# Routed experts of a hybrid decoder step: token rows gathered in quarters and transposed by VectorE, with the gate product one turn ahead

**Profile.** One profiled execution on the slowest core, in us unless ns is written; L12 is line 12 of the kernel. 1 busy time (PEld: TensorE's weight loads), 2 busy tenths in 40 slices (PEclk: granted clock), 3 DMA queues, 4 the chain that ended last, 5 costly groups with the idle time before them and its releaser, 6 DMA issues. The chain is left out here.

```text
span 2589.4 us, 41477 instructions
## 1 busy us (share of the span) xinstructions
PE 2394.2 (92%) x14967; PEld 1723.4 (67%) x14967; DVE 809.2 (31%) x2531; ACT 649.9 (25%) x1329; POOL 742.9 (29%) x714
## 2 busy tenths in 40 slices
PE   8999999998778899898899799999999999999898
PEld 6888888877645455444344477878778787887543
DVE  3654545542333443222334511111111111111233
ACT  3333333332132322121212211111111111111265
POOL 0222222223143443335442322223323222332100
PEclk9999999996698999899899899999999999999999
DMA  6000000113478996977761389999999999999421
GB/s 220 14 14 18 18 18 18 10 57 108 155 256 263 304 305 209 372 245 230 228 204 62 127 287 311 303 304 301 305 310 299 304 298 288 299 302 288 131 65 49
DMA packets 339428, 511.35 MB, mean 197 GB/s; under 512 B 38693, under 2 KB 276209, under 8 KB 338372
## 3 DMA queue, kind: packets, MB, share of 16 engines
q1 hardware_dynamic: 280404, 382.41, 44.5%
q0 software_dynamic: 41008, 108.60, 16.3%
q10 hardware_dynamic: 17856, 18.29, 2.2%
HBM read 450.07 MB, written 69.44 MB: 201 GB/s over the span
## 5 line engine op out<-in xcount | busy, mean ns | idle before, releaser
L2843 PE MATMUL p_pG<-p_xT,kept_wg 128*128 128x128 f32 (+5 forms) x2080 | 280.8, 293 | 0.9 <-DVE p_xT L3089 0.9
L2843 PEld LDWEIGHTS p_pG<-p_xT,kept_wg 128*128 128x128 f32 x2080 | 273.2, 191 | 12.3 <-issue 12.3
L2843 PE MATMUL p_pU<-p_xT,kept_wu 128*128 128x128 f32 (+5 forms) x2080 | 279.8, 293 | 0.0
L2843 PEld LDWEIGHTS p_pU<-p_xT,kept_wu 128*128 128x128 f32 x2080 | 273.2, 191 | 0.0
L2851 PE MATMUL p_pY<-kept_wd,p_hT 128*128 128x512 f32 x520 | 239.6, 603 | 0.7 <-DVE p_hT L3115 0.6
L2814 POOL DMA_INDIRECT p_xg<-scratch_n,p_rows x105 | 107.6, 1025 | 439.6 <-DVE p_rows L3094 237.0
L3115 DVE TENSOR_TENSOR p_hT<-p_sg,p_pU 128x384 f32<-128x384 f32 (+4 forms) x65 | 30.5, 469 | 556.3 <-PE p_pU L2843 556.3
L1648 POOL DMA_INDIRECT kept_area<-in_cacheT,at_rows x124 | 118.7, 957 | 251.8 <-PE at_ssS L1858 141.1
L3067 ACT ACTIVATE p_y<-p_pY,p_w_a 128x1024 f32<-128x1024 f32 x65 | 72.5, 1115 | 385.9 <-PE p_pY L2851 385.9
L2820 POOL DMA_INDIRECT scratch_acc<-p_y,p_rows_y x65 | 104.5, 1608 | 214.6 <-issue 164.7
L1648 POOL DMA_INDIRECT kept_area<-in_cache,at_rows x124 | 119.7, 965 | 160.7 <-PE at_ssV L1889 130.5
(11 more groups left out here) (514 smaller groups left out, 3668.1 us busy)
## 6 DMA issues: line engine op xcount, KB each, us to landing
kept_wg<-in_w_gate SPq DMA_DIRECT2D x65, 1024.0 KB, 8.5
kept_wu<-in_w_up SPq DMA_DIRECT2D x65, 1024.0 KB
kept_wd<-in_w_down SPq DMA_DIRECT2D x65, 1024.0 KB, 9.4
kept_area<-in_cacheT SPq DMA_DIRECT2D x326, 160.0 KB, 3.0
kept_area<-in_cache SPq DMA_DIRECT2D x326, 128.0 KB, 3.0
kept_area<-in_cacheT ACTq DMA_DIRECT2D x62, 160.0 KB
kept_area<-in_cache ACTq DMA_DIRECT2D x62, 128.0 KB
kept_area<-in_w_qkv SPq DMA_DIRECT2D x3, 2048.0 KB, 14.9
```

The costliest lines, as they stand in the source:

```text
L2843: i = pe.matmul(ps[:, m, 0:n], w[:, u, k, m * P:(m + 1) * P], xT[:, u, k, 0:n], start=(k == 0), stop=(k == KD - 1))
```

**Starting point.**

| what | value |
|---|---|
| time, median of 3 runs | 2599.23 us |
| profiled execution, its own time | 2591.2 us |
| its span | 2589.4 us |
| TensorE matmul busy | 2394.2 us (92%) |
| TensorE weight load busy | 1723.4 us (67%) |
| VectorE busy | 809.2 us (31%) |
| ScalarE busy | 649.9 us (25%) |
| GpSimd busy | 742.9 us (29%) |
| mean granted TensorE clock | 0.956 |

**Task.**

```python
def swiglu(x, wg, wu, wd):
    return (jax.nn.silu(x @ wg) * (x @ wu)) @ wd          # (n,1024) (1024,256) (1024,256) (256,1024)

def routed_experts(x2, idx, wts, wg, wu, wd):              # rows sorted by expert, in blocks of 128
    ...
    def step(out, args):
        tok, rw, e = args
        xb = xpad[tok]
        yb = swiglu(xb, wg[e], wu[e], wd[e]) * rw[:, None].astype(x2.dtype)
        return out.at[tok].add(yb), None
...
x = rmsnorm(h, g_ffn); idx, w = route(x, w_router, bias)
h = h + routed_experts(x, idx, w, ...) + swiglu(x, w_sh_gate, w_sh_up, w_sh_down)
```

**Change tried.** Each gathered token row is split into four quarters of 1 KB. One indirect DMA now fetches 32 tokens, with quarter q of token r on partition 32q + r; a turn has four such gathers and one or two for its tail. VectorE transposes the gathered tile in blocks of 32 x 32 straight into the tile of transposed rows, so TensorE's transposes and the copies out of PSUM go. To make the blocks come out in the products' order, the stage before writes the features of the normalised rows in a permuted order (four VectorE instructions for one), and loads the router's and the shared expert's weights in the matching order (eight DMAs each for one). The tables of row numbers get entries for the quarters (five more small matmuls). TensorE's order becomes up product, next turn's gate product, down product.

```diff
+QP = 32
+NQP = P // QP
...
+                def turned_rows(dst, src):
+                    for k in range(KD):
+                        sp.dma_start(dst[k % NQP * QP:k % NQP * QP + QP].rearrange("c (q h) n -> c q h n", q=NQP)[:, :, k // NQP],
+                                     src.rearrange("(q c) k n -> k c q n", c=QP)[k]).then_inc(m_w_in, 16)
...
-                        sp.dma_start(w_r[:], d["w_router"]).then_inc(m_w_in, 16)
-                        sp.dma_start(w_sh[:], d["w_sh"]).then_inc(m_w_in, 16)
+                        load_mix(1)
+                        turned_rows(w_r, d["w_router"])
+                        turned_rows(w_sh, d["w_sh"])
...
-                    dve.scalar_tensor_tensor(n2[:, u], hh[:, u], ss[:], g_bc[:], ALU.mult, ALU.mult).then_inc(n_ready, 1)
+                    def quarter(ap, q):
+                        return ap.rearrange("p (k q c) -> p q k c", k=KD, q=NQP)[:, q]
+
+                    for q in range(NQP):
+                        i = dve.scalar_tensor_tensor(n2[:, u, D // NQP * q:D // NQP * (q + 1)].rearrange("p (k c) -> p k c", k=KD),
+                                                     quarter(hh[:, u], q), ss[:], quarter(g_bc[:], q), ALU.mult, ALU.mult)
+                    i.then_inc(n_ready, 1)
...
-        xg = c.sb("p8_xg", [P, 2, 2, D])
+        xg = c.sb("p8_xg", [P, 2, NQP + MAX_TAIL // QP, D // NQP])
...
-        def fetch(pool, u, more, sem):
-
-            for a, n in ((0, P), (1, more)):
-                if n:
-                    pool.indirect_dma_start(xg[0:n, u, a], None, d["n2"].rearrange("t p n -> (t p) n"),
-                                            bass.IndirectOffsetOnAxis(ap=rows[0:n, u, a:a + 1], axis=0),
-                                            bounds_check=NT * P - 1, oob_is_err=False).then_inc(sem, 16)
+        def fetch(pool, u, tail, sem):
+
+            for n in range(NQP + tail // QP):
+                pool.indirect_dma_start(xg[:, u, n], None, d["n2"].rearrange("t p (q n) -> (t p q) n", q=NQP),
+                                        bass.IndirectOffsetOnAxis(ap=rows[:, u, n:n + 1], axis=0),
+                                        bounds_check=NT * P * NQP - 1, oob_is_err=False).then_inc(sem, 16)
...
+        def blocks_turned(dve, u, tail):
+
+            def turned(at, first, n):
+                return dve.transpose(xT[:, u, :, at:at + QP * n].rearrange("p k (g r) -> p g k r", g=n),
+                                     xg[:, u, first:first + n].rearrange("p g (k c) -> p g k c", k=KD))
+
+            i = turned(0, 0, NQP)
+            if tail:
+                i = turned(P, NQP, tail // QP)
             return i
...
+                    pool.wait_ge(xT_ready, t.e + 1)
                     pool.wait_ge(rows_ready, t2.e + 1)
                     pool.sem_inc(issuing, 1)
-                    fetch(pool, t.u, t2.more, x_in[t.u])
+                    fetch(pool, t.u, t2.tail, x_in[t.u])
...
+                def gate(t):
+                    pe.wait_ge(wg_in[t.u], t.r * 16 + 16)
+                    pe.wait_ge(xT_ready, t.e + 1)
                     if is_in(t, -1):
-                        pe.wait_ge(xb_dve, t.tails)
-                    turn_a(pe, t.u).then_inc(turned_a, 1)
...
+                        pe.wait_ge(silu_done, t.e)
+                    hidden(pe, t.u, pG, wg, P + t.more).then_inc(gate_done, 1)
+
+                def up(t):
+                    pe.wait_ge(wu_in[t.u], t.r * 16 + 16)
                     if is_in(t, -1):
                         pe.wait_ge(h_ready, t.e)
...
+                    hidden(pe, t.u, pU, wu, P + t.more).then_inc(up_done, 1)
...
                 def step(t):
-                    if not t.tail:
-                        pT_free(t)
-                    if not t.last and after(t, 1).tail:
-                        turns(after(t, 1))
-                    products(t)
+                    up(t)
+                    if not t.last:
+                        gate(after(t, 1))
+                    down(t)
...
+                def turned(t):
+                    dve.wait_ge(x_in[t.u], t.got + 16 * (NQP + t.tail // QP))
+                    blocks_turned(dve, t.u, t.tail).then_inc(xT_ready, 1)
...
-                    if not t.last and after(t, 1).tail:
+                    if not t.last:
                         if is_in(t, -1):
                             dve.wait_ge(up_done, t.e)
-                        xa(after(t, 1))
+                        turned(after(t, 1))
```

More of the change, by code:

```diff
@@ L54 @@
 FIRST, EARLY = 3, 6
+QP = 32
+NQP = P // QP
 JJ, PCC, KWW = 4, 4, R + PAGE // 2
 CHUNK = JJ * PCC * (KWW + R)
-Turn = namedtuple("Turn", "e g j u r tail more tails moved last is_static")
+Turn = namedtuple("Turn", "e g j u r tail more tails moved got last is_static")
 class Ctx:
@@ L1602, in _ @@
                         sp.wait_ge(turned, N)
-                        sp.dma_start(w_r[:], d["w_router"]).then_inc(m_w_in, 16)
                         sp.wait_ge(o_done, N)
-                        sp.dma_start(w_sh[:], d["w_sh"]).then_inc(m_w_in, 16)
+                        load_mix(1)
+                        turned_rows(w_r, d["w_router"])
+                        turned_rows(w_sh, d["w_sh"])
                         sp.dma_start(w_dn[:], d["w_sh_down"]).then_inc(m_w_in, 16)
-                        load_mix(1)
                 for t in range(NT):
@@ L2001, in route @@
                     if t == 0:
-                        pe.wait_ge(m_w_in, 16 * 3)
+                        pe.wait_ge(m_w_in, 16 * (2 * KD + 1))
                         pe.wait_ge(c_qrT, TP)
@@ L2699, in phase_experts @@
         rowf = c.sb("p8_rowf", [P, 2, E])
-        tt = c.sb("p8_tt", [E, 6 * P])
+        tt = c.sb("p8_tt", [E, 11 * P])
         rows_a = c.sb("p8_rows_a", [P, E + 1], I32)
         w_a = c.sb("p8_w_a", [P, E + 1])
-        rows_b = c.sb("p8_rows_b", [MAX_TAIL, E], I32)
+        rows_q = c.sb("p8_rows_q", [P, NQP + MAX_TAIL // QP, E + 1], I32)
+        quarter = c.sb("p8_quarter", [P, 1])
+        idx_q = c.sb("p8_idx_q", [P, NQP, 2], I32)
+        over_q = c.sb("p8_over_q", [P, NQP, 2], I32)
         part_rows = {64: c.sb("p8_half_rows", [P, E], I32), 32: c.sb("p8_quarter_rows", [P, E], I32)}
         w_b = {64: c.sb("p8_w_64", [P, E]), 32: c.sb("p8_w_32", [P, E])}
-        rows = c.sb("p8_rows", [P, 2, 2], I32)
+        rows = c.sb("p8_rows", [P, 2, NQP + MAX_TAIL // QP], I32)
         rows_y = c.sb("p8_rows_y", [P, 2, 2], I32)
@@ L2723, in phase_experts @@
         pTp = pU[:].rearrange("p m n -> p (m n)")
-        def pTb(b):
-            return pT[:].rearrange("p k n -> p (k n)")[:, 0:KD * b].rearrange("p (k n) -> p k n", k=KD)
         idx_in = s.sem("p8_idx_in")
@@ L2737, in phase_experts @@
         tables_ready = s.sem("p8_tables_ready")
[L2738 to L2742, removed]
+        xT_ready = s.sem("p8_xT_ready")
         gate_done = s.sem("p8_gate_done")
@@ L2762, in phase_experts @@
         f_x_in = s.sem("p8f_x_in")
-        f_turned = s.sem("p8f_turned")
+        f_at = s.sem("p8f_at")
         f_x_out = s.sem("p8f_x_out")
@@ L2778, in turn_at @@
             moved = [32 if b else 16 for b in TAILS]
+            got = [16 * (NQP + b // QP) for b in TAILS]
             return Turn(e=e, g=g, j=j, u=u, r=g * (n // 2) + j // 2, tail=0 if over else TAILS[j], more=0 if over else MORE_ROWS[j],
@@ L2781, in turn_at @@
                         moved=g * sum(moved[u::2]) + sum(moved[u:j:2]),
+                        got=g * sum(got[u::2]) + sum(got[u:j:2]),
                         last=over, is_static=isinstance(g, int))
@@ L2885, in _ @@
                 sp.dma_start(idx_over[:], by_expert[over_e, bass.ds(over_at, P)]).then_inc(over_in, 16)
+                for q in range(NQP):
+                    sp.dma_start(over_q[QP * q:QP * q + QP], by_expert[over_e, bass.ds(over_at, P)]
+                                 .rearrange("(g r) two -> r g two", r=QP)).then_inc(over_in, 16)
                 def step(t):
@@ L2911, in _ @@
                     pool.wait_ge(rows_ready, e + 1)
-                    fetch(pool, e, MORE_ROWS[e], x_in[e])
+                    fetch(pool, e, TAILS[e], x_in[e])
                 def gather(t, t2):
[L2915 to L2918, removed]
+                    pool.wait_ge(xT_ready, t.e + 1)
                     pool.wait_ge(rows_ready, t2.e + 1)
                     pool.sem_inc(issuing, 1)
-                    fetch(pool, t.u, t2.more, x_in[t.u])
+                    fetch(pool, t.u, t2.tail, x_in[t.u])
                 def add(t):
@@ L2945, in _, with down @@
             def _(pe):
-                def turns(t):
-                    pe.wait_ge(x_in[t.u], t.moved + (32 if t.tail else 16))
+                def gate(t):
+                    pe.wait_ge(wg_in[t.u], t.r * 16 + 16)
+                    pe.wait_ge(xT_ready, t.e + 1)
                     if is_in(t, -1):
-                        pe.wait_ge(xb_dve, t.tails)
-                    turn_a(pe, t.u).then_inc(turned_a, 1)
[L2952 to L2961, removed]
```

(78 more changed lines are left out.)

**Outcome.** Faster: a run takes 2.3% less time than it did.

The changed kernel takes 2537.07 us (median of 9 runs, 2530.99 to 2545.56), the kernel before 2599.19 us beside it (median of 10 runs, 2590.16 to 2607.89). The ratio is 0.9768, with a 95% interval from 0.9749 to 0.9787: 62 us less by the medians, 60 by the ratio. The profiled execution took 2534.4 us, with a span of 2532.6 us, 56.8 us under the span of before (2589.4 us).

A forecast was written before the change was run, and what follows sets the result against it. The prediction took TensorE's order to set the length of an expert turn, with DMA close behind. It summed 2599 - 85 (transposes) + 8 (set-up) + 8 (late data) = 2530 us, with a range from 2508 to 2595 us.

The forecast's parts named there:

- Transposes off TensorE: Expert stage, TensorE: eight full transposes a turn and eight small ones in five turns of eight go, about 85 us in 64 turns.
- The next gate product hides the wait for the hidden product: TensorE's turn: transposes had covered this wait; the next gate product, over 3.5 us long, covers it as well.
- VectorE and GpSimd stay off the path: Expert turns: VectorE transposes a turn ahead of need; GpSimd's gathers and adds take 9.7 us of a 12.8 us turn.
- Late data: Expert stage, DMA: the same 4.2 MB a turn in 12.8 us needs 330 GB/s; most should fit, 8 us charged.
- Set-up and start: GpSimd's first gathers come later, and the row-number tables and the split norm take longer: 8 us estimated.
- The other side: Expert stage: DMA is full, 1 KB packets add about 0.8 us a turn, about 2650 us; slower by over 0.2%: chance 0.18.

**Why the prediction was right, and which term was off.**

The main cause of the measured gain is TensorE's time on transposes. The kernel's expert stage ran at TensorE's pace: in its 64 turns, 899.3 us, TensorE was idle for 0.7 us. The change took the transposes from it, and the turns became 63.2 us shorter. With transposes given back to TensorE, and all else of the change kept, the ratio to the kernel before was 1.001 (0.9996 to 1.0025) for 0.9768.

**Transposes off TensorE, forecast 1.33 us a turn, 85 us.** Right. Where nothing waits for data they are worth 86.9 us: the 64 turns took 893.6 us with the transposes given back, and 806.7 us without them and with half of the down weights not loaded. TensorE's busy time fell by 85.2 us (898.6 to 813.4), but that it meets the forecast so closely is luck: 3.7 us of it are one gate product that now stands ahead of the first turn's mark, and late data stretched the rows that count as busy by some 7 us.

**The next gate product hides the wait for the hidden product.** Right, and it matters: with the gate product put back behind the down product, TensorE waited 40.8 us for the hidden product, 65 times, and the kernel took 2570.99 us, ratio 0.9882. The transposes had done two things, work and cover. Without something to take over the cover, the change would have gained some 31 us (0.0118 of 2604.33 us), about half. The new order alone gains nothing: it was in the kernel with the transposes given back.

**VectorE and GpSimd stay off the path.** Right. VectorE's block transpose of a turn's main rows takes 1.24 us, a turn ahead of its use. GpSimd was busy for 466.9 us of the 836.1 (7.3 us a turn; with pauses of 0.3 us between some six issues about 9 us, for the 9.7 of the forecast). With half of the down weights not loaded, both had the same work and TensorE was busy in 806.1 of 806.7 us.

**Late data, forecast 8 us.** This is the term that was mis-sized: it measured 29.4 us, the turns' 836.1 us against 806.7 with half of the down weights not loaded. 22 us of it show as TensorE's idle time. The forecast took the slack of a gate load as some 24 us, two turns less one product, from the order of before. In the new order, in the turn looked at, the load is issued 6.4 us after its buffer is free, behind the down load, and a turn is 1 us shorter: one gate load that was waited for had 14.2 us from its issue to its need, and it took 16.3 us. Two parts of the loss could be had back separately: with the gate load issued first the turns took 825.1 us for 836.1 (the whole time, 2536.17 us, shows no gain), with the main rows gathered whole 827.0 us for 837.4. In both, waits of over 10 us stayed, and the core moved 327 GB/s from 1600 to 2200 us, where the changed kernel moves 323 to 324. A turn moves about 4.21 MB (322 GB/s over turns of 13.06 us), and at the 12.6 us of a turn without waits it would need 334 GB/s. The transfers stop just short of it: with 0.5 MB a turn less the waits were gone and the kernel took 2514.85 us, ratio 0.9667. The forecast knew that it asked for 330 GB/s and trusted in slices of 372; there is one such slice, and it lies ahead of the expert stage (about 1036 to 1100 us), in another mix of transfers.

For what the transfers can do at most, the Trainium skill, page "DMA: Bandwidth & Descriptors", section "Bandwidth", gives about 358 GB/s of HBM for each of two cores that both stream; this kernel runs on one core. By that figure, as an estimate, 4.21 MB would take 11.8 us and nothing would have to wait. Here the mean from 1600 to 2200 us didn't pass 327 GB/s, with rows of 1 KB in two of the three weights and an accumulating scatter beside them; neither this figure nor the slice of 372 GB/s sized the stage.

**Set-up and start, forecast 8 us.** Too much: 1 to 2 us can be seen. From TensorE's last block of matmuls ahead of the expert stage to the first scaling of an expert's output it took 55.4 us before and 60.2 after, and 3.7 us of this are the second turn's gate product, done sooner. With the gate product put back behind the down product it was 58.4 us, 0.7 of them the wait for the hidden product. The stage before, with its split norm, took 380.6 us from its first wide block of matmuls (1083.7 us) to that last block before, and 376.5 to 381.9 in the seven profiles of kernels with the change.

**The end, not in the forecast.** From the last scaling to the end it took 170.4 us and takes 177.4. TensorE is done sooner, while the last additions to memory still come one after another: the last is issued 8.2 us after that scaling, for 3.7 before, and TensorE's first product of the next stage starts 21.7 us after it, for 15.1. With the gate product put back behind the down product it was 15.4 us again, so this goes with the new order; what holds the additions was not taken apart.

**The other side, 2650 us, with DMA full and 0.8 us a turn added.** Not so. It rested on a DMA share of 1.0 before, and on about 470 more packets a turn. The share went to 1.03 to 1.05 and the rate from 300 to about 322 GB/s: a share of 1.0 had not been full. GpSimd's queue shows about 406 packets a turn before (23120 in 800 us, 56.9 turns) and 465 after (24910 in 700 us, 53.6 turns), some 60 more.

Sum of the two profiles: -92.6 in the turns with nothing late, + 29.4 of late data, + 4.8 from that last block to the first scaling, + 7.0 at the end, and - 5.4 ahead of all this, which makes -56.8 us; the medians give -62, the forecast -69. The last term is no effect that was shown: that block starts anywhere from 1458.9 to 1476.4 us in the seven profiles with the change, and at 1464.3 before.

So the mechanism was right, and that the total came within 7 us of the forecast is in part luck: late data cost 21 us more than was charged and the end 7 us that were not, against which stand some 7 us less of set-up and some 4 us more saved in the turns (88.9 with the moved gate product left out, for 85); the rest is the variation ahead of the stage.

**What to carry to other kernels.**

Work taken from the busiest engine is worth its busy time only as far as the next resource has room: work out the rate that the shorter turn asks for, and the time from issue to need of each load in the new order, not the old. If the work that goes away also stood in a wait, something else has to stand there, or the gain shrinks, here by half. When a product is moved a step forward, move the load that refills its buffer forward in the issuing engine's order too; here that was worth 11 us inside the turns, though not yet in the time of the whole.

**What the runs showed of the hardware that was not expected.**

- A mean DMA share of 1.00 over hundreds of microseconds was no sign that the engines were full. Nearly the same mix went from 303 GB/s at a share of 1.01 (1600 to 2200 us before) to 327 GB/s at 1.06 (with the gate load first). What did change with the late weights was the time of SyncE's issue of a load: 0.37 to 0.38 us in the turns before, at most 0.9 us with half of the down weights not loaded, and up to 7.88 us in the changed kernel. With the gate load first:

```profile
1904.83 3.16 SPq L2814 DMA_DIRECT2D kept_wg<-in_w_gate  x1
1908.08 8.83 SPq L2820 DMA_DIRECT2D kept_wd<-in_w_down  x1
```

- VectorE's transpose in blocks wrote 128 x 1024 float32 from SBUF to SBUF in 1.24 us, through access patterns that put 32 tokens of a quarter beside each other. The Trainium skill, page "VectorE: DVE Perf Modes", section "The three transpose paths", says that this transpose works on 32 x 32 blocks alone and not across 128 partitions. The case agrees: one VectorE instruction transposes the whole tile only because the gather in quarters has brought each block to the partitions where it is wanted; with the rows gathered whole the features came out of place. That gather costs 10 us in the turns.
- Splitting each main row of 4 KB into four pieces raised the packets in the records of GpSimd's queue by only about a tenth (19181 to 21263 in 600 us), not fourfold.
